# Moving the softmax division of a banded attention behind the weighing of V

### What is the reference?

```python
def chunk_attend(q, k, v, bias, key_valid):
    s = jnp.einsum('bnqhd,bnkhd->bnhqk', q, k).astype(jnp.float32) * (HEAD_DIM ** -0.5)
    s = s + bias.astype(jnp.float32)[None, None]
    if key_valid is not None:
        s = jnp.where(key_valid[None, :, None, None, :], s, NEG_INF)
    p = jax.nn.softmax(s, axis=-1).astype(v.dtype)
    return jnp.einsum('bnhqk,bnkhd->bnqhd', p, v)
```

### What was edited?

The shares are turned and weighed without having been divided by their row sums. VectorE inverts the sums of four turns with one instruction. Before it weighs a pair, TensorE spreads the four columns of inverses over 64 partitions each, with matmuls of a broadcast column against the identity, into the columns of `o_psum` beside the weighed values. ScalarE copies the spread inverses to SBUF (`copy_inverses`), VectorE multiplies the weighed values by them (`divide`), and the high and low parts are taken from that product, one turn later than before. `out_lo` is still what the next use of `o_psum` waits for. For the sample frames the inverse is the scale of a copy that was there before.

```diff
--- before.py
+++ after.py
@@ -200,6 +200,8 @@
         start = at[0]
         oa_hi = place(at, "oa_hi", [P, FT, W], F32R)
         oa_lo = place(at, "oa_lo", [P, FT, W], F32R)
+        inv = place(at, "inv", [P, OWN])
+        o_share = place(at, "o_share", [P, OWN])
         xh = place([start], "xh", [P, KD, C_U])
 
 
@@ -329,7 +331,8 @@
         xs_ready, vs_parts, vs_ready = sem("xs_ready"), sem("vs_parts"), sem("vs_ready")
         keys_done, run_evac, run_hi, run_lo = sem("keys_done"), sem("run_evac"), sem("run_hi"), sem("run_lo")
         x_packed = sem("x_packed")
-        scored, shifted, exped, normed = sem("scored"), sem("shifted"), sem("exped"), sem("normed")
+        scored, shifted, exped, inverted = sem("scored"), sem("shifted"), sem("exped"), sem("inverted")
+        inv_copied, divided = sem("inv_copied"), sem("divided")
         turned, t_copied, pv_done = sem("turned"), sem("t_copied"), sem("pv_done")
         px_done, px_copied, px_turned = sem("px_done"), sem("px_copied"), sem("px_turned")
         ox_hi, ox_lo = sem("ox_hi"), sem("ox_lo")
@@ -745,13 +748,22 @@
 
             def turn(t):
 
-                pe.wait_ge(normed, t + 1)
+                pe.wait_ge(exped, t + 1)
                 for j in range(5):
                     k = min(P, width(t) - j * P)
                     last = pe.transpose(scores(t)[0:k, j * P:(j + 1) * P], shares(t)[:, j * P:j * P + k],
                                         ident[:, :])
                 last.then_inc(turned, 1)
 
+            def spread_inverses(n):
+
+                pe.wait_ge(inverted, n + 1 if n < FT - 1 else FT + 1)
+                for p in range(2):
+                    for e in range(2):
+                        t = TURN_OF[4 * n + 2 * e + p]
+                        pe.matmul(o_psum[half(e), OWN + p * P:OWN + (p + 1) * P],
+                                  stats[:, t, 2:3].to_broadcast([P, HD]), ident[:, :], start=True, stop=True)
+
             def weigh(n, parts=(1, 2, 3, 4, 0, 5)):
 
                 if parts[0] == 1:
@@ -759,6 +771,7 @@
                     if n:
 
                         pe.wait_ge(out_lo, n)
+                    spread_inverses(n)
                 for j in parts:
                     q0, q1 = {0: (0, P), 5: (P, OWN)}.get(j, (0, OWN))
                     for e in range(2):
@@ -1104,9 +1117,13 @@
                 act.activation(turned_shares(n)[:, e, p:p + 5, p * P:(p + 1) * P], src[:, 0:BAND].rearrange("p (j n) -> p j n", j=5),
                                ACT.Copy).then_inc(t_copied, 1)
 
+            def copy_inverses(n):
+                act.wait_ge(pv_done, n + 1)
+                act.activation(inv[:, :], o_psum[:, OWN:2 * OWN], ACT.Copy).then_inc(inv_copied, 1)
+
             def take_high(n):
-                act.wait_ge(pv_done, n + 1)
-                act.activation(oa_hi[:, n, 0:OWN], o_psum[:, 0:OWN], ACT.Copy).then_inc(out_hi, 1)
+                act.wait_ge(divided, n + 1)
+                act.activation(oa_hi[:, n, 0:OWN], o_share[:, :], ACT.Copy).then_inc(out_hi, 1)
 
             def sample_out(e):
 
@@ -1128,7 +1145,9 @@
                 exponential(t + 1)
                 copy_turned(t)
                 if t >= 2 and pv_pair(t - 2) is not None:
-                    take_high(pv_pair(t - 2))
+                    copy_inverses(pv_pair(t - 2))
+                if t >= 3 and pv_pair(t - 3) is not None:
+                    take_high(pv_pair(t - 3))
                 if t in NEGATE_AT:
                     negate(NEGATE_AT[t])
                 if t == LN_MEAN - 1:
@@ -1145,12 +1164,15 @@
             exponential(14)
             copy_turned(13)
             exponential(SAMPLE_TURN)
-            take_high(2)
+            copy_inverses(2)
             copy_turned(14)
             copy_turned(SAMPLE_TURN)
             exponential(16)
+            take_high(2)
             act.wait_ge(px_done, 1)
-            act.activation(sx[:, :], bank(7)[:, 0:P], ACT.Copy).then_inc(px_copied, 1)
+            act.wait_ge(inverted, FT)
+            act.activation(sx[:, :], bank(7)[:, 0:P], ACT.Copy,
+                           scale=stats[:, SAMPLE_TURN, 2:3]).then_inc(px_copied, 1)
             copy_turned(16)
             act.wait_ge(px_turned, 1)
             for e in range(2):
@@ -1168,6 +1190,7 @@
                 act.activation(oc_hi[:, k, :], y[:, k, :], ACT.Copy).then_inc(conv_hi, 1)
 
             swish(0)
+            copy_inverses(FT - 1)
             swish(1)
             take_high(FT - 1)
             act.wait_ge(u_sent, 32)
@@ -1430,15 +1453,18 @@
                 dve.tensor_tensor_reduce(out=shares(t)[:, 0:width(t)], in0=src, in1=b, op0=ALU.add, op1=ALU.min,
                                          scale=-1.0, scalar=BIG, accum_out=stats[:, t, 0:1]).then_inc(shifted, 1)
 
-            def normalize(t):
-                dve.wait_ge(exped, t + 1)
-                link(dve.reciprocal(stats[:, t, 2:3], stats[:, t, 1:2]))
-                pr = shares(t)[:, 0:width(t)]
-                dve.tensor_scalar(pr, pr, stats[:, t, 2:3], None, ALU.mult).then_inc(normed, 1)
+            def invert(t0, t1):
+
+                dve.wait_ge(exped, t1)
+                dve.reciprocal(stats[:, t0:t1, 2:3], stats[:, t0:t1, 1:2]).then_inc(inverted, 1)
+
+            def divide(n):
+                dve.wait_ge(inv_copied, n + 1)
+                dve.tensor_tensor(o_share[:, :], o_psum[:, 0:OWN], inv[:, :], ALU.mult).then_inc(divided, 1)
 
             def take_low(n):
                 dve.wait_ge(out_hi, n + 1)
-                dve.tensor_tensor(oa_lo[:, n, 0:OWN], o_psum[:, 0:OWN], oa_hi[:, n, 0:OWN].bitcast(F32),
+                dve.tensor_tensor(oa_lo[:, n, 0:OWN], o_share[:, :], oa_hi[:, n, 0:OWN].bitcast(F32),
                                   ALU.subtract).then_inc(out_lo, 1)
 
             def sample_out(e):
@@ -1473,7 +1499,6 @@
             pack_low(AHEAD - 2)
             evacuate(AHEAD - 1)
             shift(0)
-            normalize(0)
             pack_low(AHEAD - 1)
 
             def negate(n):
@@ -1493,9 +1518,12 @@
                     pack_low(t + AHEAD)
                 taps(tapped, min(tapped + TURN_TAPS, DVE_TAPS))
                 tapped = min(tapped + TURN_TAPS, DVE_TAPS)
-                normalize(t + 1)
+                if pv_pair(t) is not None:
+                    invert(t - 3, t + 1)
                 if t >= 2 and pv_pair(t - 2) is not None:
-                    take_low(pv_pair(t - 2))
+                    divide(pv_pair(t - 2))
+                if t >= 3 and pv_pair(t - 3) is not None:
+                    take_low(pv_pair(t - 3))
                 if t == 0:
                     dve.wait_ge(vs_parts, 1)
                     vs = v[0:DEC, VT - 1, :]
@@ -1504,18 +1532,17 @@
                 if t == LN_SUM:
                     ln_total()
             shift(12)
+            invert(8, 12)
             shift(13)
-            normalize(12)
             negate(W_OUT + 3)
             shift(14)
-            normalize(13)
+            negate(W_OUT + 4)
             shift(SAMPLE_TURN)
-            normalize(14)
-            negate(W_OUT + 4)
-            normalize(SAMPLE_TURN)
             shift(16)
+            divide(2)
+            invert(12, 16)
             take_low(2)
-            normalize(16)
+            invert(16, 17)
             dve.wait_ge(ln_root, 1)
             for k in range(FT):
                 dve.tensor_tensor(y[:, k, :], y[:, k, :], ssum[:, 0:W], ALU.mult).then_inc(ln_scaled, 1)
@@ -1524,6 +1551,7 @@
                 last = dve.tensor_tensor(oa_lo[half(e), 0:FT, OWN:W], sample_out(e),
                                          oa_hi[half(e), 0:FT, OWN:W].bitcast(F32), ALU.subtract)
             last.then_inc(ox_lo, 1)
+            divide(FT - 1)
             take_low(FT - 1)
             for k in range(FT):
                 conv_low(k)
```

### What does the profiler show before the change?

How to read it: one execution, slowest core, us unless ns; L and a number is a source line. 1 busy time by engine, 2 the same in 40 slices (tenths; PEclk the granted TensorE clock), 3 DMA queues, 4 the chain that set the end, 5 groups by cost and what they waited for, 6 DMA issues and landing times.

```text
span 389.3 us, 7185 instructions; the slowest of 8 cores (388.1 to 389.3 us)
## 1 busy us (share of the span) xinstructions
PE 374.7 (96%) x2886; PEld 355.7 (91%) x2886; DVE 241.2 (62%) x480; ACT 221.8 (57%) x378; POOL 105.6 (27%) x76
## 2 busy tenths in 40 slices
PE   8999999999999998899999999999999999999992
PEld 7899877899889996699899999999999999999991
DVE  3779984998997987626955445445435452454533
ACT  4595677865666577735875454554544554454431
POOL 2001202123020041000034453454354353444420
PEclk9999999999999999999999999999999999999998
DMA  7998689893989789508556565555555556666613
GB/s 207 318 305 230 176 133 271 209 229 84 253 193 232 170 253 249 104 0 247 188 179 198 165 193 189 172 199 171 180 198 166 192 184 199 186 206 214 179 46 110
DMA packets 23513, 73.74 MB, mean 189 GB/s; under 512 B 3476, under 2 KB 4116, under 8 KB 23352
## 3 DMA queue, kind: packets, MB, share of 16 engines
q1 hardware_dynamic: 19160, 58.06, 48.6%
q0 software_dynamic: 4032, 14.68, 16.8%
q10 hardware_dynamic: 288, 0.53, 0.4%
HBM read 71.07 MB, written 2.45 MB: 189 GB/s over the span
## 4 chain that ended last, share of the span: by engine, by line
PE 70%; DVE 12%; DMA 10%; ACT 4%; issue 2%; SPq 1%; DVEq 0%; POOL 0%
PE s_psum L562 9%; PE s_psum L563 9%; PE s_psum L567 9%; PE a_psum L563 6%; PE a_psum L567 6%; PE a_psum L562 6%; DMA w_hi<-w_units 6%; DVE y L1284 4%; PE r_psum L562 3%; PE r_psum L563 3%; PE r_psum L567 3%; PE o_psum L766 2%; DVE y L1306 2%; DMA gains_xu<-x_u 2%; PE o_psum L563 2%
## 5 line engine op out<-in xcount | busy, mean ns | idle before, releaser
L493 POOL TENSOR_TENSOR w_lo<-w_raw,w_hi 128x1024 fp32r<-128x1024 f32 x32 | 79.9, 2498 | 135.4 <-ACT w_hi L941 135.4
L941 ACT ACTIVATE w_hi<-w_raw 128x1024 fp32r<-128x1024 f32 x81 | 85.3, 1054 | 28.0 <-DMA w_raw<-w_units 27.8
L1237 DVE TENSOR_TENSOR w_lo<-w_raw,w_hi 128x1024 fp32r<-128x1024 f32 x49 | 61.0, 1245 | 28.8 <-ACT w_hi L941 28.8
L562 PE MATMUL s_psum<-f_hi,w_hi 128*128 128x260 f32 x168 | 41.3, 283 | 0.0
L563 PE MATMUL s_psum<-f_lo,w_hi 128*128 128x260 f32 x168 | 41.3, 283 | 0.0
L1284 DVE SCALAR_TENSOR_TENSOR y<-u,cst,y 128x256 f32<-128x256 f32 x80 | 33.8, 480 | 0.7
L512 POOL DMA_DIRECT2D w_lo<-w_units x14 | 12.9, 922 | 74.7 <-ACT w_lo L946 63.7
L563 PEld LDWEIGHTS s_psum<-f_lo,w_hi 128*128 128x128 f32 x168 | 31.7, 189 | 0.0
L562 PEld LDWEIGHTS s_psum<-f_hi,w_hi 128*128 128x128 f32 x168 | 31.5, 188 | 0.0
L1201 ACT ACTIVATE p_hi<-tmp 128x260 fp32r<-128x260 f32 x22 | 9.3, 422 | 31.7 <-DVE tmp L1575 31.7
L1197 ACT ACTIVATE tmp<-tmp 128x260 f32<-128x260 f32 x22 | 9.3, 422 | 27.3 <-DVE tmp L1568 27.3
(11 more groups left out here) (335 smaller groups left out, 1071.8 us busy)
## 6 DMA issues: line engine op xcount, KB each, us to landing
w_raw<-w_units SPq DMA_DIRECT2D x81, 512.0 KB, 3.8
w_hi<-w_units POOLq DMA_DIRECT2D x14, 512.0 KB, 10.1
w_lo<-w_units POOLq DMA_DIRECT2D x14, 512.0 KB, 8.2
comb<-band_bias SPq DMA_DIRECT2D x14, 320.0 KB, 7.2
xh<-x_h SPq DMA_DIRECT2D x4, 482.0 KB, 7.9
xt_halo<-x_t SPq DMA_DIRECT2D x1, 1536.0 KB, 9.2
cache<-cache_kT SPq DMA_DIRECT2D x1, 1024.0 KB, 7.4
cache<-cache_v SPq DMA_DIRECT2D x1, 1024.0 KB, 16.9
```

Source lines behind the costliest of these rows:

```text
L493: pool.tensor_tensor(w_lo[:, n % SLOTS, :], w_raw[:, n % SLOTS, :], w_hi[:, n % SLOTS, :].bitcast(F32), ALU.subtract).then_inc(lo_done["po ...
L562: pe.matmul(out, wh, hi(k), start=start and k == kts[0], stop=False)
L941: act.activation(w_hi[:, n % SLOTS, :], w_raw[:, n % SLOTS, :], ACT.Copy).then_inc(hi_done, 1)
L1237: dve.tensor_tensor(w_lo[:, n % SLOTS, :], w_raw[:, n % SLOTS, :], w_hi[:, n % SLOTS, :].bitcast(F32), ALU.subtract).then_inc(lo_done["dve ...
```

### How long did it take before?

| what | before |
|---|---|
| measured time, median of 3 runs (lowest to highest) | 392.73 us (392.37 to 392.77) |
| span of the profiled execution, slowest core | 389.3 us |
| spans of the eight cores | 388.1 to 389.3 us |
| TensorE matmuls busy | 374.7 us, 96% |
| VectorE busy | 241.2 us, 62% |
| ScalarE busy | 221.8 us, 57% |
| GpSimd busy | 105.6 us, 27% |
| chain that ended last, by engine | TensorE 70%, VectorE 12%, DMA 10%, ScalarE 4% |

### What happened to the run time?

Change in run time: +0.52%.

| | before | changed |
|---|---|---|
| measured time, median of 10 runs | 392.55 us | 394.60 us |
| ratio, 95% interval | | 1.0052 (1.0030 to 1.0074) |
| span of the profiled execution, slowest core | 389.3 us | 393.4 us |
| mean span of the eight cores | 388.75 us | 390.88 us |
| VectorE busy on that core | 241.2 us | 233.7 us |

What follows compares the result with a forecast made beforehand. TensorE was taken to set the pace: +2.2 us spreading, +1.0 us late low part, -1.0 us first turns and -0.3 us last turns gave +1.9 us, so 394.6 us, range 392.4 to 396.4.

Steps and rivals of the forecast that it cites:

- TensorE sets the pace and VectorE's relief pays little: From 88 to 166 us: freeing VectorE pays only at waits ending on it, about 1.0 us first turns, 0.3 us last.
- The spreading matmuls: New work in TensorE's queue: 0.07 us a record, 0.55 us a pair, 2.2 us for four pairs, nothing hidden.
- The late low part: Pair 1's low part, taken a turn later behind a ScalarE copy, starts fill and score 12 1.0 us later.
- what VectorE saves upstream: VectorE's savings before pair 1's low part, already allowed for in the 1.0 us later start of fill and score 12.
- The sum, 394.6 us: Whole kernel: +2.2 + 1.0 - 1.0 - 0.3 = +1.9 us, so 394.6 us.
- The strongest way to the other side: Spreads cost 0.3 us a pair, low part early, most waits return: 391.5 us; chance of faster 0.15.

### Why the change made the kernel slower, and where the prediction missed

**The main cause.** The change made the kernel 2.0 us slower. TensorE sets the pace of this attention, and the change gave it a wait and more work, while it took work from an engine that was hardly waited for. The larger part is the wait: the matmuls that fill time ahead of score 12 (the scores of the thirteenth turn) may overwrite the weighing bank only once the low part of the second pair of heads was taken, and the change takes that part a turn later, behind a ScalarE queue of keys, exponential and copy. TensorE stood still for 2.7 us there, score 12 started 1.5 us later, and on six of eight cores of the profiled execution the granted clock then fell to 0.50 for some 3 us, which cost those cores another 0.6 to 1.0 us. With that one wait moved to the moment at which the product leaves the bank, the stretch from the first turning to the output projection fell from 70.87 to 68.70 us (68.08 us in the kernel before), and the time to 1.0008 of before (0.9983 to 1.0034), from 1.0052. The 0.6 us that remain are four spreads of inverses, 1.7 us, less the 1.1 us that the missing passes of VectorE gave back.

**TensorE sets the pace and VectorE's relief pays little: held.** The prediction read from TensorE's waits that only some 1.3 us end on VectorE, although 17 passes of 0.55 us vanish. From the starts of the records 0.83 us came back ahead of the first weighing, 0.12 us between the first two and 0.44 us in the last turns, 1.4 us together; with the wait moved and three of four spreads left out the stretch was about 67.4 us on five of eight cores, which makes it 1.1 us. VectorE's busy time fell by 7.5 us.

**The spreading matmuls, forecast at 0.55 us a pair with nothing hidden: right in kind, a little too dear.** A pair's spread takes 0.49 us from its start to that of the weighing, and leaving three of four out shortened the stretch by 1.3 us, 0.43 us each; so four are worth 1.7 us, not 2.2 us. The prediction took 0.07 us a record, down from the 0.11 us of the full-width matmuls that spread the roots. The half-width weighing, 24 records in 2.38 us, would have given 0.05 to 0.06 us for 128 columns, by an estimate from its 16 records of 256 columns and 8 of 128, and that is what was measured. The page "TensorEngine Tiling (Array Packing)" of the Trainium skill, section "Theoretical Speedup", gives up to twice the speed where one dimension is 64 or less. The trace agrees: eight records for 128 output partitions took 1.05 us, eight for 64 take 0.66 us, a step of 0.11 against 0.06 us.

**The late low part, forecast to cost 1.0 us: the step that was mis-sized.** The place, the queue and the wait were as forecast, the amount was not: 1.5 us of late start, and 2.1 to 2.5 us with the clock on the cores that lost it. Three things were left out of the sum. The forecast took off what VectorE saves upstream, but the two spreads ahead of that place had used that up: score 11, the one before, started 47.8 us after the first turning in both kernels. And the fill of 0.5 us, which before lay inside the wait for keys, now lies behind the new wait and ahead of score 12; the forecast let both start at once. The third was the clock, which no step of the prediction spoke of: in the kernel before TensorE stood still for 1.1 us at this place, and all eight cores stayed at 1.00. With matmuls put into the wait the start was as late, but the clock stayed at 1.00 on all eight cores and the stretch was 70.2 us on all, not 71.1 us on most. Over all the runs compared the fall looks rarer than in the one profiled: the mean granted clock of all cores was 0.9934 in the changed kernel, against 0.9951 in the kernel before and 0.9952 with the wait filled, where one such fall takes 0.0043 off a core; by estimate some four in ten cores had it. On the rise and fall of the clock, the page "TensorE: Matmul & The Clock Gate" of the Trainium skill, section "What's actually happening", says that the full clock isn't the state at rest, but that activity releases it. The trace agrees: at work through the same stretch, no core fell to 0.50.

**The sum, 394.6 us, was met by errors that cancel, and the exact figure by luck.** On the cores that lost the clock the attention cost 3.0 us, not the 1.9 us of the forecast, on the other two 2.1 us, 2.8 us in the mean; and the rest of the kernel took 0.7 us less than in the trace of before (222.28 against 222.97 us), which leaves the 2.1 us of the mean spans, near the 2.0 us of the measured times. That 0.7 us isn't explained: the traces of all four experiments show the last 199 us of the kernel (from the feed-forward part's first matmul) 0.6 to 0.7 us shorter than the one trace of before, also the one whose attention was shorter than before. So it doesn't come from the later arrival. It doesn't seem to lie in that one execution alone: with the wait moved, with that and one spread, and with the wait filled, the mean span of a core over the runs differs from the kernel before's by +0.33, -0.90 and +1.65 us (each known to about 0.15 us), each 0.3 to 0.5 us less than the stretches of the traces say (+0.62, -0.49 and +2.10 us). What shortens the rest stays open.

**The strongest way to the other side**, by which the changed kernel would have come out faster, needed spreads of 0.3 us, an early low part and most waits back. The first two failed, the third came true in part, and even with the wait moved and one spread left the ratio was only 0.9980 (0.9960 to 1.0001).

### What carries over to other kernels?

Before work is moved off an engine, count the waits that end on it at the engine that sets the pace, not its busy time: here 7.5 us of relief were worth 1.1 to 1.4 us. When a step is added between a result and the buffer that it frees, move every wait on that buffer to the last instruction that really reads it; here one stale semaphore cost 2.2 us of the attention, more than the 1.7 us of the added matmuls. And a matmul that is there to keep TensorE busy must not itself stand behind the wait that it should bridge.

### What did the hardware show that was not expected?

- After 2.7 us of standing still TensorE's granted clock fell from 1.00 to 0.50 (1.2 of 2.4 GHz) on six of eight cores and not on the other two, whose timeline from the first turning up to there was the same within 0.1 us; with three spreads left out, on five of eight. Where TensorE ran matmuls through that time, and where it stood still for 0.9 and 1.2 us (with the fill's wait moved) or 1.1 us (before), none of eight fell there. Nor did single waits of about 2 us bring it down: 2.06 us ahead of score 0 on core 7 of the changed kernel, and 1.99 us at the same place on a core of the kernel with the filled wait, left the clock at 1.00.
- So cores with the same program and the same wait ended the attention 1.0 us apart, where in the kernel before all eight agreed within 0.04 us.
